# 32-wide diagonal blocks, both tiles' inverses made together, a router in portions and scatters that skip rows

## The chip, the cores and the metric

The kernel runs on one core of a Trainium2 chip, in one launch. The metric is device time in microseconds (us): 2548.16 us before the change, the median of three runs (2547.45 to 2553.89).

The core has five engines that work side by side, each through its own list of instructions: PE (TensorE, matrix products), DVE (VectorE), ACT (ScalarE), POOL (GpSimd) and SP (SyncE, which here only issues DMAs). They meet at semaphores alone. PE's products land in eight PSUM banks.

## The reference, cut to what matters

One layer of a hybrid encoder on 2048 tokens of 1024 values, all float32. A gated DeltaNet with 4 heads of 128 and a convolution branch share one input projection and one output projection; a mixture of experts follows (top group of 4, then top 2 of its 8 experts), and a last RMSNorm.

```python
# gated DeltaNet, chunks of 64 tokens, per head
a_mat = where(strict, beta * (kc @ kc^T) * decay, 0)           # strictly lower
rhs   = concat([beta * vc, beta * exp(gc) * kc])
sol   = triangular_solve(a_mat + eye, rhs, lower, unit_diagonal)
def step(S, inp):                                              # one chunk after the other
    v_new = u_i - w_i @ S
    o_i   = q_i @ S + qk_i @ v_new
    S     = S * gl_i + k_i^T @ v_new
...
# mixture of experts: sort the 4096 (token, expert) pairs by expert, then
y   = (silu(xb @ w_gate[e]) * (xb @ w_up[e])) @ w_down[e]      # in blocks of slots
out = zeros.at[tok_s].add(y[dest] * w_s)
```

## The kernel before, in words

Four passes follow one another, and all engines meet between them.

**Pass 1, the DeltaNet (`deltanet_pass`, 0 to 985 us).** The tokens go in 8 groups of 256, each of two tiles of 128. A group's turn has two kinds of work on PE. One is the chain of this group: `prepare` for tile 0 and 1 (decays, the Gram matrices, A), the solution of I + A, and the step of the state. The other is the input projection of the next group, cut into units of four matrix products ("fill", `quarters`; L420, L432, L445), which PE is given between the steps of the chain. The turn before group 0 has only the projection; in the last group the fill is part of the convolution branch's projection (`glu_eighths`, L462). The order of the instructions is written out by hand for each engine; `Signal.after` makes an engine wait for a count of another's steps. Groups 1 to 4 run in a loop on the chip, the others are written out.

The inverse of I + A (128 x 128 for each tile and head) is built from its diagonal blocks up. POOL masks A down to diagonal blocks of 16 (L1109), DVE folds them into rows of 16 columns (`base_rows`, L916), and SP moves the rows by DMA into `base_blocks` (`sol`, L380), where a partition holds a block of 16 rows of all four heads: 8 partitions for a tile, 16 in all. There DVE substitutes row by row (`base_inverse`, L930 and L933, 14 steps of two operations) and makes the transposed copy (L936). SP brings both back, `base_inverse_rows` and `base_inverseT_rows` (L385); POOL takes them from the identity (L1123) and spreads them into `inverse` (T_) and `inverseT` (M) of a tile (L1127). PE then merges blocks to pairs: level 16 (L538, L554, L557, with a masked A from POOL, L1117, a copy by ACT and two subtractions by DVE), level 32 (L570, L578, L580) and level 64 (L587, L593). After these come the solution itself (L599), and with `v_new` the output (L604) and the state's update (L608). `solve` does all of that for tile 0 and then for tile 1, with one unit of fill between steps.

At the end of a group's turn DVE and ACT finish what the next group needs: the short convolution of its q, k and v (`convolve`, L851 and L854) and one SiLU over all of it (L781). Then PE can begin the next `prepare(0)` (L490).

**Pass 2** (985 to 1545 us) is the convolution branch, the output projection and the router's logits. **Pass 3** (to 1580 us, `router_pass`) sorts the pairs: DVE makes one-hot matrices of token and block, PE multiplies them (L1807), and DVE writes a table of rows (`slot_entries`, two columns). **Pass 4** (to the end, `expert_pass`) runs 78 blocks of 64 slots: POOL gathers the block's rows and the sums so far by indirect DMAs, PE does the three products (L1948, L1960), DVE adds and norms, and POOL scatters the sums (`store_sums`, L2146) and the normed rows (`store_normed`, L2152) by the same column of the table. A token has two blocks; the second one's normed row is the output.

## Time and profile before

| | |
|---|---|
| median of the three runs | 2548.16 us |
| the profiled execution: its own time, its span | 2557.54 us, 2555.7 us |
| busy, share of the span: PE, DVE, ACT, POOL | 91%, 55%, 27%, 17% |
| the chain that ended last: PE, DVE, ACT, issue, DMA | 79%, 10%, 4%, 3%, 3% |
| moved by hardware queue q1, by POOL's software queue q0 | 274.44 MB, 82.86 MB |

The span reaches from the first to the last instruction. A busy engine is not yet the one that decides: busy shares are means over passes with different limits. The timeline lists an engine's work in order of time; in brackets stands how long the engine was idle before an instruction and what released it. PEclk is TensorE's granted clock, 1.00 being 2.4 GHz and half of it 1.2 GHz. An f32 product leaves two records in the trace, so a unit of four products counts x8 there; the lists of instructions below count it x4.

### The profile page before, as it was taken

How to read it: one execution, taken by the hardware profiler on the slowest of the kernel's cores; microseconds unless marked ns; L12 is line 12 of the kernel's file. 1: busy time of each engine (PE TensorE's matmuls, PEld its weight loads, DVE VectorE, ACT ScalarE, POOL GpSimd, SP SyncE). 2: the span in 40 equal slices, each digit the busy share in tenths (PEclk: the TensorE clock that was granted, in tenths of full speed). 3: DMA queues.
4: the chain of work that ended last, by engine and by line, in shares of the span. 5: the costliest groups of instructions: out<-in, count | busy, mean ns of one | idle time of the engine just before them, and what ended most of it. 6: DMA issues, size and time to landing. Idle time of an engine off the chain costs nothing.

```text
span 2555.7 us, 42202 instructions
## 1 busy us (share of the span) xinstructions
PE 2326.9 (91%) x14304; PEld 1624.2 (64%) x14305; DVE 1412.8 (55%) x3508; ACT 697.3 (27%) x1717; POOL 433.5 (17%) x423
## 2 busy tenths in 40 slices
PE   7989898998989668999999884999999999989997
PEld 6878787787978556677677452555555555545554
DVE  3557565665656566999889925333333333333333
ACT  2322313133232312222222120222222223222222
POOL 0102010110201010000000001323333333323332
PEclk9989898998989767999999886999999999999999
DMA  5001000000000401121121126594967874899654
GB/s 182 20 1 29 27 3 28 2 29 1 29 27 3 160 1 36 53 81 71 60 74 58 58 91 263 202 415 152 354 252 304 337 303 153 325 417 393 262 202 155
DMA packets 100954, 358.66 MB, mean 140 GB/s; under 512 B 18032, under 2 KB 32496, under 8 KB 84464
## 3 DMA queue, kind: packets, MB, share of 16 engines
q1 hardware_dynamic: 75568, 274.44, 28.1%
q0 software_dynamic: 25280, 82.86, 9.0%
q8 instruction: 60, 0.98, 0.2%
q14 instruction: 46, 0.38, 0.0%
HBM read 291.72 MB, written 63.96 MB: 139 GB/s over the span
## 4 chain that ended last, share of the span: by engine, by line
PE 79%; DVE 10%; ACT 4%; issue 3%; DMA 3%; SPq 0%; POOL 0%; DVEq 0%; ACTq 0%; POOLq 0%
PE bank L1948 22%; PE bank L432 12%; PE bank L1960 10%; PE bank L1299 7%; PE bank L1334 7%; DVE conv_out L1490 3%; PE bank L445 3%; PE bank L420 2%; PE bank L1935 2%; DMA expert_w<-in_w_up 2%; PE bank L1956 2%; PE bank L1364 1%; DVE conv_out L1044 1%; PE bank L1292 1%; ACT qkv L781 1%
## 5 line engine op out<-in xcount | busy, mean ns | idle before, releaser
L1948 PE MATMUL bank<-expert_w,gathered_T 128*64 128x256 f32 x4992 | 578.0, 385 | 16.9 <-DMA expert_w<-in_w_up 10.6
L1948 PEld LDWEIGHTS bank<-expert_w,gathered_T 128*64 128x64 f32 x4992 | 355.9, 138 | 237.8 <-issue 63.5
L432 PE MATMUL bank<-hT,mixer_weights 128*128 128x256 f32 x1536 | 354.8, 385 | 0.0
L432 PEld LDWEIGHTS bank<-hT,mixer_weights 128*128 128x128 f32 x1536 | 288.9, 193 | 37.6
L1960 PE MATMUL bank<-expert_w,hidden_T 128*64 128x512 f32 x1248 | 298.2, 598 | 0.0
L2071 DVE COPY gate_rows<-bank 128x128 f32<-128x128 f32 x156 | 45.5, 292 | 321.5 <-ACT sigmoid_gate L2010 321.5
L1299 PE MATMUL bank<-hT,mixer_weights 128*128 128x256 f32 x896 | 198.2, 383 | 0.8 <-ACT hT L1387 0.7
L1490 DVE SCALAR_TENSOR_TENSOR conv_out<-glu,dw_taps,conv_out 128x256 f32<-128x256 f32 x480 | 192.9, 490 | 0.0
L1299 PEld LDWEIGHTS bank<-hT,mixer_weights 128*128 128x128 f32 x896 | 172.0, 192 | 25.5 <-ACT hT L1387 1.6
L2152 POOL DMA_INDIRECT out<-normed_sums,entries_store x78 | 77.9, 999 | 560.6 <-DVE normed_sums L2066 551.0
L1490 DVE SCALAR_TENSOR_TENSOR conv_out<-qkv,dw_taps,conv_out 128x256 f32<-128x256 f32 x420 | 169.2, 491 | 0.0
L1960 PEld LDWEIGHTS bank<-expert_w,hidden_T 128*64 128x64 f32 x1248 | 82.7, 136 | 109.8 <-issue 89.1
L2010 ACT ACTIVATE sigmoid_gate<-bank 128x128 f32<-128x128 f32 x156 | 43.2, 277 | 390.9 <-PE bank L1948 390.9
L1334 PE MATMUL bank<-mixer_weights,y_dn_columns 128*128 128x512 f32 x256 | 122.6, 624 | 12.9 <-issue 9.0
L854 DVE SCALAR_TENSOR_TENSOR qkv<-u_raw,conv_taps,qkv 128x256 f32<-128x256 f32 x288 | 123.0, 486 | 0.3
L1334 PE MATMUL bank<-mixer_weights,y_cf_columns 128*128 128x512 f32 x256 | 115.1, 592 | 0.0
L1817 POOL IOTA count_down<- 128x8 f32 x1 | 0.1, 143 | 608.6 <-DVEq L2255 608.6
L445 PE MATMUL bank<-mixer_weights,hT 128*128 128x320 f32 x256 | 102.6, 547 | 0.0
L1102 POOL TENSOR_TENSOR decay_upper<-decay_upper,consts 128x512 f32<-128x512 f32 x16 | 20.3, 1271 | 477.6 <-ACT decay_upper L727 477.6
L1334 PEld LDWEIGHTS bank<-mixer_weights,y_dn_columns 128*128 128x128 f32 x256 | 50.6, 201 | 73.1 <-issue 68.8
L2002 ACT ACTIVATE square_junk<-sum_rows 128x512 f32<-128x512 f32 x78 | 49.1, 630 | 170.7 <-DVE sum_rows L2060 170.7
L676 ACT ACTIVATE u_raw<-bank 128x512 f32<-128x512 f32 x48 | 28.7, 598 | 234.0 <-PE bank L432 234.0
(311 smaller groups left out, 3341.5 us busy)
## 6 DMA issues: line engine op xcount, KB each, us to landing
expert_w<-in_w_gate SPq DMA_DIRECT2D x64, 1024.0 KB
expert_w<-in_w_up SPq DMA_DIRECT2D x64, 1024.0 KB
expert_w<-in_w_down SPq DMA_DIRECT2D x64, 1024.0 KB
x_group<-in_x SPq DMA_DIRECT2D x16, 1024.0 KB, 5.9
residual<-in_x SPq DMA_DIRECT2D x8, 1024.0 KB, 9.4
x_rows<-x_mixed SPq DMA_DIRECT2D x8, 1024.0 KB, 5.1
h_rows<-h_ffn SPq DMA_DIRECT2D x8, 1024.0 KB, 6.7
mixer_weights<-in_w_in SPq DMA_DIRECT2D x3, 2048.0 KB, 16.6
```

What stands on the lines that cost most here:

```text
L420: ins = eng.matmul(dst[:, j * BA_TAIL:(j + 1) * BA_TAIL], hT[:, k, j * P:(j + 1) * P], w_sb[:, k, 4 * DN - Z_TAIL:DN_COLS], start=(k == 0) ...
L432: ins = eng.matmul(dst[:, (q // 2) * G_TOK:(q // 2 + 1) * G_TOK], w_sb[:, k, c * P:(c + 1) * P], hT[:, k, :], start=(k == 0), stop=(k == K ...
L445: ins = eng.matmul(dst[:, 0:Z_HEAD], hT[:, k, j * P:(j + 1) * P], w_sb[:, k, 3 * DN:3 * DN + Z_HEAD], start=(k == 0), stop=(k == KD - 1))
L854: eng.scalar_tensor_tensor(out=dst[:, c, :], in0=src, scalar=w, in1=dst[:, c, :], op0=ALU.mult, op1=ALU.add).then_inc(conv.sem, 1)
L1299: ins = eng.matmul(ring[b][:, part * G_TOK:(part + 1) * G_TOK], w_cf[:, k, c * P:(c + 1) * P], hT[:, k, :], start=(k == 0), stop=(k == KD ...
L1334: ins = eng.matmul(outb[half][:, :], y[:, k % CB, j * P:(j + 1) * P], w_o[:, k, half * HALF:(half + 1) * HALF], start=(k == 0), stop=(k == ...
L1490: ins = eng.scalar_tensor_tensor(out=dst[:, b, :], in0=src[:, b, tap:tap + G_TOK], scalar=w, in1=dst[:, b, :], op0=ALU.mult, op1=ALU.add)
L1935: ins = eng.transpose(bX[c // 2][:, c % 2 * P:(c % 2 + 1) * P], x_near[:, c::KC], ident)
L1948: ins = eng.matmul(bGU[part][q * TOK:(q + 1) * TOK, 0:2 * COLS], xT[:, c, j * TOK:(j + 1) * TOK], wgu[half][:, :, k, at:at + COLS], start= ...
L1956: eng.transpose(bH[part][:, 0:P], ha[part][:, :], ident).then_inc(hT_full.sem, 1)
L1960: ins = eng.matmul(bY[q * TOK:(q + 1) * TOK, :], haT[part][:, j * TOK:(j + 1) * TOK], wd[half][:, 2 * j + part, q * ROW:(q + 1) * ROW], st ...
L2152: eng.indirect_dma_start(out=out, out_offset=rows_of(e_s[k]), in_=out_rows[k][:, :], in_offset=None) \
```

## The change

**Blocks of 32.** `BASE` is 32, so merge level 16 goes: its three sets of products on PE, ACT's copy, DVE's two subtractions, POOL's mask. The substitution now has 30 steps of two operations. A partition holds one block of one head: 32 partitions, 4 for a tile and head. As a tile's heads no longer share a partition, each DMA moves one tile and one head: 8 in, 8 back for `inverse` and 8 back for `inverseT`, where there were 2, 2 and 2. POOL spreads both tiles in one go (`expand`).

**Both inverses first.** M and T_ are kept for each tile. PE makes all merges of both tiles (`inverses`) before the first solution (`solved`), and starts them when POOL has spread all four. DVE's and ACT's orders follow.

PE's instructions in a turn, from the end of `prepare(1)` to the middle of the first merges. Before:

```order
L420 MATMUL bank<-mixer_weights,hT 128x200 x16
L432 MATMUL bank<-hT,mixer_weights 128x256 x48
L521 MATMUL bank<-consts,qkv 128x128 x4
L525 MATMUL bank<-consts,qkv 128x128 x4
L432 MATMUL bank<-hT,mixer_weights 128x256 x4
L538 MATMUL bank<-inverseT,a_level 128x64 x4
L545 MATMUL bank<-state,qkv 128x128 x4
L548 MATMUL bank<-state,qkv 128x128 x4
L432 MATMUL bank<-hT,mixer_weights 128x256 x4
L554 MATMUL bank<-x_level,inverse 128x64 x4
L557 MATMUL bank<-inverse,x_level 128x64 x4
L432 MATMUL bank<-hT,mixer_weights 128x256 x4
```

After:

```order
L514 MATMUL bank<-consts,qkv 128x128 x4
L518 MATMUL bank<-consts,qkv 128x128 x4
L411 MATMUL bank<-mixer_weights,hT 128x200 x16
L423 MATMUL bank<-hT,mixer_weights 128x256 x4
L530 MATMUL bank<-state,qkv 128x128 x4
L534 MATMUL bank<-state,qkv 128x128 x4
L423 MATMUL bank<-hT,mixer_weights 128x256 x60
L541 MATMUL bank<-inverseT,a_mat 32x32 x16
L423 MATMUL bank<-hT,mixer_weights 128x256 x8
```

The state's products (L545, L548; now L530, L534) come ahead of the merges, 60 products of fill stand in one run ahead of the first merge, and that first merge is level 32 of both tiles (L541).

PE's end of the turn after the change, from tile 0's output on (L609) to tile 1's output (L609, L615) and the transposition of the finished rows (L463):

```order
L436 MATMUL bank<-mixer_weights,hT 128x320 x2
L609 MATMUL bank<-v_new,qk_decayed 128x128 x4
L615 MATMUL bank<-v_scaled,k_rows 128x128 x4
L436 MATMUL bank<-mixer_weights,hT 128x320 x4
L530 MATMUL bank<-state,qkv 128x128 x4
L534 MATMUL bank<-state,qkv 128x128 x4
L436 MATMUL bank<-mixer_weights,hT 128x320 x4
L600 MATMUL bank<-solve_rhs,inverseT 128x128 x4
L436 MATMUL bank<-mixer_weights,hT 128x320 x4
L609 MATMUL bank<-v_new,qk_decayed 128x128 x4
L615 MATMUL bank<-v_scaled,k_rows 128x128 x4
L463 MATMUL bank<-consts,y_rows 128x128 x4
```

Tile 1's output now stands last of the products, and no fill follows it.

DVE's instructions after the change, from the state's update of tile 0 (L1022) to the decay of the state for tile 1 (L998); the last convolutions of the turn come behind them:

```order
L1022 TENSOR_TENSOR state<-state,bank 128x512
L982 TENSOR_TENSOR v_scaled<-bank,row_factors 128x512
L1028 TENSOR_TENSOR o_rows<-o_rows,bank 128x512
L1030 TENSOR_TENSOR o_rows<-o_rows,row_factors 128x512
L987 TENSOR_TENSOR solve_rhs<-bank,row_factors 128x512
L990 TENSOR_TENSOR solve_rhs<-v_scaled,solve_rhs 128x512
L1034 TENSOR_REDUCE o_sumsq<-v_new 128x4
L871 SCALAR_TENSOR_TENSOR x_group<-x_group,x_rstd,norm_mix_rows 128x1024
L1044 TENSOR_TENSOR y_rows<-o_rows,o_rstd 128x512
L1047 TENSOR_TENSOR y_rows<-y_rows,conv_out 128x512
L996 TENSOR_TENSOR o_rows<-bank,decays 128x512
L998 TENSOR_TENSOR state<-state,decays 128x512
```

Twelve operations of the state steps and of the norm stand ahead of the last convolutions; before, these were spread between the merges.

**The last group's weights.** The load of the output projection's weights (`w_out`) moves on SP's queue from ahead of the block DMAs to behind them. Before:

```order
L366 DMA mixer_weights<-in_w_in 128x8x256 x4
L352 DMA x_group<-in_x 128x2x1024
L373 DMA mixer_weights<-in_w_out 128x1024 x8
L389 DMA y_dnT<-y_columns 128x4x256
L380 DMA base_blocks<-base_rows 8x16x64 x2
L385 DMA base_inverse_rows<-base_blocks 128x1x64 x2
L385 DMA base_inverseT_rows<-base_blocksT 128x1x64 x2
```

After:

```order
L353 DMA mixer_weights<-in_w_in 128x8x256 x4
L339 DMA x_group<-in_x 128x2x1024
L380 DMA y_dnT<-y_columns 128x4x256
L366 DMA base_blocks<-base_rows 4x32x32 x8
L373 DMA base_inverse_rows<-base_blocks 128x1x32 x8
L373 DMA base_inverseT_rows<-base_blocksT 128x1x32 x8
L377 DMA mixer_weights<-in_w_out 128x1024 x8
```

The other weight load (`in_w_in`) stays where it was.

**Router and scatters.** The one-hot matrices are made in four portions of 8 chunks, so PE starts its products after the first. The table gets two more columns: rows nobody reads are marked beyond the bounds, and the scatters check bounds. So a pad is not stored, nor the sum of a token's second block, nor the normed row of its first. The load of the last norm's weights moves from the experts' SP list into the router's.

The diff, cut to its core:

```diff
-BASE_L = 4
+BASE_L = 5
-    sol, solT = [sb(n, [2 * N_BASE, BASE, H, BASE]) for n in ("base_blocks", "base_blocksT")]
+    N_SOL = 2 * H * N_BASE
+    sol, solT = [sb(n, [N_SOL, BASE, BASE]) for n in ("base_blocks", "base_blocksT")]
...
                 for j in range(2):
                     reduced.after(eng, it.g * 2 + j)
-                    eng.dma_start(sol[j * N_BASE:(j + 1) * N_BASE, :, :, :].rearrange("b r h c -> b (r h c)"),
-                                  rows_A[:, j, :]).then_inc(base_in.sem, 16)
+                    for h in range(H):
+                        at = (j * H + h) * N_BASE
+                        eng.dma_start(sol[at:at + N_BASE, :, :].rearrange("b r c -> b (r c)"),
+                                      rows_A[:, j, h * BASE:(h + 1) * BASE]).then_inc(base_in.sem, 16)
                 for rows, blocks, k in ((rows_N, sol, sol_steps.per - 1), (rows_NT, solT, sol_steps.per)):
                     sol_steps.after(eng, it.g, k)
                     for j in range(2):
-                        eng.dma_start(rows[:, j, :], blocks[j * N_BASE:(j + 1) * N_BASE, :, :, :]
-                                      .rearrange("b r h c -> b (r h c)")).then_inc(rows_in.sem, 16)
+                        for h in range(H):
+                            at = (j * H + h) * N_BASE
+                            eng.dma_start(rows[:, j, h * BASE:(h + 1) * BASE], blocks[at:at + N_BASE, :, :]
+                                          .rearrange("b r c -> b (r c)")).then_inc(rows_in.sem, 16)
+            if not it.fill:
+                for k in range(KD):
+                    eng.dma_start(env["w_o"][:, k, :], env["w_out"][k * P:(k + 1) * P, :]).then_inc(env["w_o_in"], 16)
...
+        def inverses(it, fill):
+            g, T1 = it.g, it.g * 2 + 1
...
+            expanded.after(eng, g, 2)
+            settle()
+            for j in range(2):
+                mid_x(j)
+            fill(2)
+            expanded.after(eng, g)
...
+            for j in range(2):
+                x_copied.after(eng, g, 2 * j + 2)
+                settle()
+                mid_d(j)
+            fill(2)
+            for j in range(2):
+                inv.after(eng, g, 4 * j + 4)
+                settle()
+                last_x(j)
+            fill(2)
+            for j in range(2):
+                x_copied.after(eng, g, 5 + j)
+                settle()
+                last_d(j)
+            fill(2)
...
-                for _ in range(13):
-                    fill()
-                solve(it, 0, fill)
-                solve(it, 1, fill)
+                key_value_transposes(it, 0)
+                fill(2)
+                state_products(it, 0)
+                fill(15 if it.fill else 14)
+                inverses(it, fill)
+                solved(it, 0)
+                fill(1)
+                key_value_transposes(it, 1)
+                fill(1)
+                outputs(it, 0)
+                fill(2)
+                state_products(it, 1)
+                fill(2)
+                solved(it, 1)
+                fill(2)
+                outputs(it, 1)
...
+            if it.chain:
+                y_transpose(it, it.g, 0)
...
+        for k in range(CH // OH_CH):
+            cs = slice(k * OH_CH, (k + 1) * OH_CH)
+            op("oh_tok", eng.tensor_tensor(oh_tok[:, cs, :], mid(tok64[:, :], OH_CH), bcast(tf[:, cs], TOK), ALU.is_equal))
+            op(f"oh_b{k}", eng.tensor_tensor(oh_blk[:, cs, :], mid(blk64[:, :], OH_CH), bcast(bf[:, cs], NB), ALU.is_equal))
...
-            eng.indirect_dma_start(out=x_rows, out_offset=rows_of(e_s[k]), in_=y[k][:, :], in_offset=None) \
+            eng.indirect_dma_start(out=x_rows, out_offset=rows_of(e_s[k], 2), in_=y[k][:, :], in_offset=None,
+                                   bounds_check=SEQ * PARTS - 1, oob_is_err=False) \
                 .then_inc(sums_out[k].sem, 16)
```

## Rows read from the trace of the kernel before

**Rows 1.** Windows: bounds, length, engines' busy us (count), PEclk, DMA share, GB/s.

```profile
197.70:306.90 109.20, 99.78 (x643) 86.59 (x642) 70.12 (x152) 32.09 (x61) 14.45 (x13) 0.92 0.06 17
...
1580.00:2555.70 975.70, 939.43 (x6870) 514.58 (x6870) 352.19 (x1096) 275.87 (x937) 310.39 (x316) 0.98 0.72 278
```

**Rows 2.** Timeline of PE, group 1: start, length, line, operation, count, idle.

```profile
202.47 5.58 PE L420 MATMUL bank<-mixer_weights,hT 128*128 128x200 f32 x32
207.89 20.88 PE L432 MATMUL bank<-hT,mixer_weights 128*128 128x256 f32 x96
...
231.21 1.00 PE L538 MATMUL bank<-inverseT,a_level 128*128 128x64 f32 x8
...
244.41 0.68 PE L587 MATMUL bank<-inverseT,a_mat 64*64 64x64 f32 x8
...
290.70 1.88 PE L604 MATMUL bank<-v_new,qk_decayed 128*128 128x128 f32 x8 [2.14 <-ACT v_new L763]
...
297.45 1.84 PE L490 MATMUL bank<-consts,qk_squares 128*128 128x1 f32 x16
```

**Rows 3.** Timeline of DVE, the same group, around the substitution.

```profile
206.92 1.02 DVE L916 TENSOR_REDUCE base_rows<-a_level 128x64 f32<-128x512 f32 x1 [0.86 <-POOL a_level L1109]
...
210.46 0.25 DVE L930 TENSOR_TENSOR base_update<-base_blocks 16x56 f32<-16x56 f32 x1 [0.86 <-DMA base_blocks<-base_rows]
...
215.40 0.38 DVE L930 TENSOR_TENSOR base_update<-base_blocks 16x224 f32<-16x224 f32 x1
...
220.03 0.20 DVE L933 TENSOR_TENSOR base_blocks<-base_blocks,base_update 16x56 f32<-16x56 f32 x1
220.26 1.03 DVE L936 COPY base_blocksT<-base_blocks 16x1024 f32<-16x1024 f32 x1
```

**Rows 4.** Timeline of SP's queue (SPq) and of POOL, same stretch.

```profile
220.26 1.33 SPq L385 DMA_DIRECT2D base_inverse_rows<-base_blocks  x2
221.71 1.26 SPq L385 DMA_DIRECT2D base_inverseT_rows<-base_blocksT  x2
...
224.89 0.83 POOL L1123 TENSOR_TENSOR base_inverseT_rows<-base_identity,base_inverseT_rows 128x128 f32<-128x128 f32 x1 [15.60 <-DMA base_inverseT_rows<-base_blocksT]
...
226.27 1.31 POOL L1127 TENSOR_TENSOR inverseT<-base_inverseT_rows,consts 128x512 f32<-128x512 f32 x1
```

**Rows 5.** DMA, 220 to 225: busy tenths by slice; queue's packets, MB, share.

```profile
DMA  0000000000001332334444323333335333210000
...
q1 hardware_dynamic: 544, 0.13, 20.7%
```

**Rows 6.** Lines, 70 to 860: operation, shapes, count, busy us, mean ns.

```profile
L854 DVE SCALAR_TENSOR_TENSOR qkv<-u_raw,conv_taps,qkv 128x256 f32<-128x256 f32 x252 | 108.2, 487 | 0.3
...
L781 ACT ACTIVATE qkv<-qkv 128x3072 f32<-128x3072 f32 x8 | 22.1, 2763 | 0.1
...
L998 DVE TENSOR_TENSOR state<-state,bank 128x512 f32<-128x512 f32 x14 | 9.5, 682 | 5.2 <-PE bank L608 5.2
```

**Rows 7.** Timelines of DVE and PE in the last group.

```profile
880.91 0.24 DVE L930 TENSOR_TENSOR base_update<-base_blocks 16x56 f32<-16x56 f32 x1 [10.30 <-DMA base_blocks<-base_rows]
...
984.85 0.23 DVE L1565 TENSOR_SCALAR mean_weights<-consts 128x128 f32<-128x128 f32 x1 [5.15 <-SPq L2255]
...
897.43 1.94 PE L538 MATMUL bank<-inverseT,a_level 128*128 128x64 f32 x8 [19.08 <-POOL inverseT L1127]
```

**Rows 8.** Timelines of PE and DVE in the router and after.

```profile
1564.41 7.21 PE L1807 MATMUL bank<-r_block_onehot,r_token_values 128*64 128x100 f32 x128 [13.45 <-DVE r_block_onehot L1767]
...
1562.54 3.55 DVE L1767 TENSOR_TENSOR r_block_onehot<-r_block_slot,r_bf 128x1600 f32<-128x1600 f32 x2
...
1571.67 0.26 DVE L1782 COPY r_found<-bank 128x100 f32<-128x100 f32 x1 [4.63 <-PE bank L1807]
...
1578.04 0.21 DVE L2042 COPY entries_gather<-slot_entries 128x1 int32<-128x1 int32 x2 [3.50 <-DMA norm_final_rows<-in_norm_final]
```

**Rows 9.** Waits of PE, 1575 to end: waited for, us, times, longest.

```profile
PE bank L1948 <- DMA expert_w<-in_w_up: 10.6, 3, 6.0
```

More of the change, by code:

```diff
@@ L370, in body @@
             load_x(it.g + 2)
-            if not it.fill:
-                for k in range(KD):
-                    eng.dma_start(env["w_o"][:, k, :], env["w_out"][k * P:(k + 1) * P, :]).then_inc(env["w_o_in"], 16)
             if it.y_before:
@@ L507, in prepare @@
                 qk_d.after(eng, T - 1)
+            else:
+                ktok_in.after(eng, T - 1)
             for h in range(H):
@@ L597, in solve, with solved, outputs @@
+        def solved(it, j):
+            T = it.g * 2 + j
+            inv.after(eng, it.g, 9 + j)
             rhs.after(eng, T)
             for h in range(H):
-                ins = eng.matmul(B3[:, h, :], M[:, h, :], R[:, h, :], start=True, stop=True)
+                ins = eng.matmul(B3[:, h, :], M[j][:, h, :], R[:, h, :], start=True, stop=True)
             ins.then_inc(vhat_full.sem, 1)
-            fill()
+        def outputs(it, j):
+            T = it.g * 2 + j
+            if j == 1:
+                o_sum.after(eng, T - 1, 1)
@@ L605, in solve @@
             ins.then_inc(o2_full.sem, 1)
+            if j == 0:
+                inv.after(eng, it.g)
             vd_in.after(eng, T)
@@ L609, in solve, with fill @@
             ins.then_inc(ds_full.sem, 1)
-            fill()
         def body(it):
             quarter = quarters(it) if it.fill else glu_eighths(it)
-            fill = lambda: next(quarter, None)
+            def fill(n):
+                for _ in range(n):
+                    next(quarter, None)
             if it.chain:
@@ L798, in body @@
                     gate_exps(it.g + 1)
-                for b in range(3):
+                for b in range(4):
                     take(it, f"c{b}")
-                if not it.fill:
-                    take_glu(it, 0)
-                solve(it, 0)
-                solve(it, 1)
+                    if not it.fill and b < 2:
+                        take_glu(it, b)
+                for j in range(2):
+                    take_mid_x(it, j)
+                take(it, "c4")
+                for j in range(2):
+                    take_last_x(it, j)
+                norm(it.g + 2)
+                take_new(it, 0)
+                take(it, "c5")
+                if not it.fill:
+                    take_glu(it, 2)
+                take_keys(it, 1)
+                take(it, "z0")
+                output_norm(it, 0)
+                if it.fill:
+                    silu(it)
+                take_new(it, 1)
+                if it.fill:
+                    after_silu(it)
+                else:
+                    take_glu(it, 3)
+                take(it, "z1")
+                output_norm(it, 1)
+                take_y(it, 0)
                 return
@@ L1068, in body @@
                 convolve(it, 1, 0)
-                solve(it, 0)
-                solve(it, 1)
+                if not it.fill:
+                    conv_ops(12)
+                for j in range(2):
+                    mid_level(it, j)
+                convolve(it, 1, 1)
+                convolve(it, 2, 0)
+                if not it.fill:
+                    glu_part(it, 1)
+                    conv_ops(6)
+                for j in range(2):
+                    last_level(it, j)
+                convolve(it, 2, 1)
+                convolve(it, 3, 0)
+                if not it.fill:
+                    conv_ops(4)
+                decayed(it, 0)
+                convolve(it, 3, 1)
+                convolve(it, 4, 0)
+                if not it.fill:
+                    conv_ops(4)
+                new_state(it, 0)
+                scaled_values(it, 1)
+                output_sum(it, 0)
+                right_side(it, 1)
+                output_sumsq(it, 0)
+                normed(it.g + 2, (0,))
+                output_rows(it, 0)
+                from_state(it, 1)
+                convolve(it, 4, 1)
+                convolve(it, 5, 0)
+                convolve(it, 5, 1)
+                decayed(it, 1)
+                normed(it.g + 2, (1,))
+                new_state(it, 1)
+                output_sum(it, 1)
+                output_sumsq(it, 1)
+                output_rows(it, 1)
                 if not it.fill:
@@ L1635, in router_pass @@
     found = sb("r_found", [P, NB])
+    later = sb("r_later_visit", [P, CH])
+    mark, row0 = [sb(f"r_mark{k}", [P, NB]) for k in range(2)], sb("r_row", [P, NB])
     zero_rows = sb("r_zero_rows", [P, D])
```

432 lines of the change are left out of this document (193 added, 239 removed).

## The prediction, on record before the changed kernel ran

> **What bounds the kernel now.** I read the stages by window first. In a steady turn of pass 1 PE is busy 99.8 of 109.2 us, at PEclk 0.92; in the expert pass 939.4 of 975.7 [rows 1]. So PE sets the time nearly everywhere, and whatever a change takes off PE counts only if nothing else in the turn takes its place. Next came PE's timeline of one turn: the projection begins at 202.47, the first merge at 231.21 with no idle time ahead of it, and the only longer idle ahead of the state steps is 2.14 us before tile 1's output at 290.70; the next `prepare` begins at 297.45 [rows 2]. The chain that makes the 16-wide inverses runs beside this: DVE's second reduction ends at 207.94 (206.92 + 1.02), the substitution begins at 210.46, its last step ends at 220.23 [rows 3], SP issues four DMAs from 220.26, POOL begins on the rows at 224.89 and on the first spread at 226.27 [rows 4]. The first tile is thus spread at 227.6, nearer than 4 us to PE's arrival. The question is what happens when this chain gets longer and PE's list still waits at one place for all of it.
>
> **The substitution.** 28 operations on 4480 elements a partition take 9.8 us (210.46 to 220.23). The rows of 56 and 224 elements (0.20 and 0.38) give 1.07 ns an element [rows 3], so 0.18 us is left for each operation. Now there are 60 operations and 9920 elements: 10.7 + 10.6 = 21.3 us, 11.5 more. That the partitions are twice as many I take to cost nothing, since a row of 128 partitions, 512 elements in 0.68 us [rows 6], is no slower an element.
>
> **The block DMAs.** Before, the rows back are 4 DMAs in which one side has 8 partitions. SP needs 1.33 us and 1.26 us to issue a pair [rows 4], 0.65 each; the data moves from 221.5 to 224.5 (slices 13 to 36 [rows 5]), 1.2 us after the last step and 0.4 before POOL begins. The queue's 544 packets are 4 times 128 rows and 8 more, one more for each partition of the narrow side, and the busy share reaches 4 tenths and never passes half of the 16 engines [rows 5]; I read this as 8 engines. 20.7% of 16 engines in 5 us are 16.6 us, or 30 ns a packet. Now there are 16 DMAs of 128 rows with 4 partitions on the narrow side. On 4 engines that is 33 packets on each, at 27 to 30 ns about 0.9 us, more than the issue: 1.2 + 16 x 0.9 + 0.4 = 16.0 us from the last step to POOL, where it was 4.7 (220.23 to 224.89). If the issue alone sets it, 16 x 0.65 and the same ends make 12.1. If four engines take 44 ns a packet (3.0 us of wall time for 68 packets on each of eight), it is 24.9. I take 16.0, as the packet's own row is the nearest. Of the DMAs in, four are now left behind the second reduction where it was one: three more, 0.65 to 0.9 each, 2.2 us.
>
> The Trainium skill ("DMA: Bandwidth & Descriptors", section "Why a DMA increments its semaphore by 16 and not by 1") says that a hardware-issued DMA runs on the largest number of engines up to 16 that divides the slowest dimension of both sides. The 136 packets of a DMA before agree with 8; by that rule the new ones run on 4 and the return is the 16.0, and if they stayed on 8 it would be the 12.1.
>
> **When the first merge can start.** From the second reduction's end R: 4.7 (2.5 before, 2.2 more), 21.3, 16.0, POOL's two subtractions of twice the columns (1.45) and two spreads at 1.31 [rows 4]: R + 46.0, in this turn 254.0. Call it T. PE gets there earlier: before, 28.7 us lie between 202.47 and 231.21; now three more units of fill (12 take 20.88, so 1.74 each [rows 2]) and the state's products (1.9, twice half of the 1.88 that the same shape takes at the lower clock) come first: 238.4. So PE waits some 15.6 us where it did not wait.
>
> **From T to the next turn.** PE has, up to tile 0's output, 10 units (17.4), eight merges at about 0.68 (5.4), solution, transpositions and outputs (3.9): T + 26.8. Then DVE sets the end, since its list puts eleven operations of 512 elements (0.68 each, 7.5), one of 1024 (1.4) and ten convolution operations (0.487, 4.9) ahead of the SiLU: T + 40.6. SiLU 2.76 [rows 6], ACT's copy of `v_new` 0.5 (a sixth of SiLU's elements), tile 1's two sets of products at the lower clock, 3.8, as at 290.70, and the transposition: T + 48.4 = 302.4 is the next `prepare`. PE has no fill left in the last of it and waits about 8 us, where it waited 2.14. The next turn starts 4.9 us late, and 1.1 more by my count since DVE and ACT still hold tile 1's output norm when PE begins. Merge level 16, gone, takes 5 us off PE, ACT's copies and DVE's subtractions, but all of it inside these waits: it buys nothing. Seven turns (groups 0 to 6) at 6.0: **+42 us**. Bounds: 3.9 a turn less, 8.9 more by the DMAs; and 5 either way for the order after T, where the clock alone can cost 2: the first merge after 19.08 idle takes 1.94, and 1.00 in the steady turn [rows 2, 7].
>
> **The last group.** DVE waits 10.30 us for its blocks (from 870.6, its second reduction's end, to 880.91), PE 19.08 us for the first merge, and pass 2 begins at 984.85 on DVE [rows 7]. With the 4 MB of `w_out` behind the block DMAs, the blocks can be there 4.7 after the reduction, and I add one for the other load: 876.4. Then 21.3, 16.0 and 4.1: T is 917.8, 20 us later than the merge before. But both inverses are then done at once, and a unit of fill is half as large here: 48.4 less SiLU (2.8), the ten convolution operations (4.9) and half of ten units (8.7) leave 32 to the end of tile 1's output. Its norm is five operations of 512 elements on DVE (3.4) with ACT's steps between them, which I put at twice that: 10. Then come 36 convolution operations that stand behind it (17.5), and the pass ends at 977.3, or 978 with the meeting: **-7 us**, -13 to +3. What covers the load is the second pass, which needs the weights only later.
>
> **Router and start of the experts.** DVE's one-hot matrices end at 1566.1, PE's product of them at 1571.6, having begun at 1564.41 and lasted 7.21 [rows 8]. In four portions a quarter of it (1.8) is left behind DVE's end, which comes 1.2 later for the added operations: -2.4. Seven small operations on the table add 1.3. The 3.50 us of waiting for the norm's weights at 1578.04 go, nearly all: **-4.5** together, 0 to -6.
>
> **Scatters.** PE waits 10.6 us for expert weights in three places [rows 9]. Each of the two scatters moves 78 x 128 rows of 2 KB, 20.4 MB; 8.4 MB are read by somebody. 24 MB less of some 272 MB in this pass (278 GB/s over 975.7 us [rows 1]) leave room, but PE is already at 96%: **-3**, 0 to -10.6. POOL's longer check is covered, being busy 310 of 975.7.
>
> **Sum.** Against the profiled execution's own 2557.54 us (span 2555.7): +42 - 7 - 4.5 - 3 = +27.5. It lies 9.4 above the median of the three; the steps are differences, so I put them on the median, 2548.16: **2576 us**.
>
> **Rivals.** 1. *The return is bound by SP's issue* (12.1): 3.9 less in each of 8 turns, -31, so 2545, about the time before. For it: the engines' share in the slices stays below 5 tenths, so they weren't full [rows 5]. Against: twice the packets for the bytes. 2. *The inverses stay hidden, PE the bound; faster.* If the return of the rows took about what it took (4.7), T would be 242.7, PE would wait only 4 us, and each of 8 turns would gain 11.3 on the forecast: 2576 - 90 = 2486. The same side is reached if DVE's list after T is shorter than I sum it: from 7 us a turn on. It decides where the return is below about 12 us. For it: idle time on the engines of the DMAs, 5 us less PE work. Against: 16 issues at 0.65 already fill 10.4. 3. *Four engines are slower still*, or the lower clock lasts through the merges: 8.9 a turn more, 2647. For it: the 3.0 us of wall time; PE's 1.94 after the wait [rows 7]. Against: the packets' own time is 30 ns. 4. That the change does not do what it says: the skipped rows or the portions may win nothing, worth 7.5 us; that is inside the ranges of the others.
>
> **How the numbers follow.** What counts as no change is 0.3%, 7.6 us. The forecast has 0.44, with a range of its own of 2557 to 2597, all but 0.02 of it slower. Rival 1 has 0.22: 0.10 same, 0.08 faster, 0.04 slower. Rival 2 has 0.17, all faster; rival 3 0.17, all slower. Faster 0.25, same 0.12, slower 0.63. The range leaves out the far half of rivals 2 and 3: 2505 to 2635.
>
> **What would show it.** In the changed profile: `base_update` to the last step 21 us; 16 DMAs back over some 14 us and POOL beginning 16 us after the last step; PE idle 15 us ahead of the first merge, released by POOL's spread; SiLU ending 43 us after T and PE idle ahead of the last outputs of a turn; a turn of 115 us. If POOL begins within 12 us, or the wait ahead of the merges is under 8 us, the forecast is wrong on the DMAs; if it is as said and the turn is still shorter than 109, the sum after T is wrong; if the experts' pass falls by over 10 us, the scatters were worth more than PE's waits show.

## The result: 0.6% faster, where slower was forecast

In eleven runs of each kernel the changed one took 2539.07 us (2534.17 to 2541.68), the kernel before 2551.93 (2546.79 to 2562.66). The ratio is 0.9943 with a 95% interval of 0.9929 to 0.9957: 14.5 us less. The forecast was 2576 us, with a chance of 0.63 for slower. The time lies inside the range of 2505 to 2635, but the direction was wrong.

The two profiled executions differ by more than that, 2555.7 to 2532.5 us of span, because the one of before is 5.6 us above its median and the one of after 4.7 below its own, so they show where time moved, and the ratios show how much.

I split both profiles where a turn of pass 1 begins (the first products of `prepare(0)`), at the first instruction of pass 2 on DVE, and at the first table entry that the experts take. The windows of before, with the columns of [rows 1]: the seven turns of groups 0 to 6, one of them, the last group, and the experts:

```profile
77.30:850.60 773.30, 706.70 (x4476) 614.27 (x4477) 474.37 (x1061) 222.94 (x423) 106.53 (x84) 0.91 0.06 16
406.40:523.10 116.70, 104.22 (x641) 91.00 (x640) 69.22 (x152) 32.22 (x61) 14.30 (x12) 0.88 0.06 16
850.60:984.80 134.20, 86.79 (x517) 73.69 (x515) 80.72 (x166) 28.81 (x65) 13.98 (x12) 0.70 0.23 80
1578.04:2555.70 977.66, 939.43 (x6870) 514.58 (x6870) 352.46 (x1099) 275.87 (x937) 311.12 (x316) 0.98 0.72 278
```

The same of the kernel after; here the single turn is the one that the steps below go through:

```profile
78.20:857.00 778.80, 640.68 (x4141) 568.41 (x4142) 503.15 (x1256) 219.45 (x409) 79.68 (x70) 0.88 0.07 18
186.70:299.10 112.40, 91.64 (x594) 81.15 (x593) 72.66 (x181) 31.54 (x59) 11.38 (x10) 0.88 0.07 19
857.00:976.70 119.70, 65.07 (x469) 58.17 (x468) 87.27 (x197) 28.52 (x63) 11.38 (x10) 0.73 0.28 91
1564.04:2532.50 968.46, 935.44 (x6870) 512.84 (x6870) 352.55 (x1099) 276.55 (x938) 314.35 (x316) 0.99 0.66 256
```

The seven turns took 773.3 us and take 778.8: a turn went from 110.5 to 111.2 us, where +6.0 was forecast. PE is busy 91.5 us in a turn in place of 101.0. Of these 9.4 us, 6.1 are the three sets of products of merge level 16 (42.8 us over the seven turns); the rest is not taken apart. The turn did not get shorter by any of it. The last group fell from 134.2 to 119.7, the experts from 977.7 to 968.5. Router and start of the experts gave 4.6 (1547.15 to 1578.04 before, 1537.72 to 1564.04 after, from the router's first products to the first entry), pass 2 some 1.3. So pass 1 got 8 us shorter in this pair, all of it in its last group, and the rest is behind it. The profiles of e1 and e2 below, which have the two kinds of pass 1 as well, show the same for the last group (134.0 and 117.9 us) and a larger loss in the turns (110.1 and 111.6).

The steps of one turn, timelines of DVE, of SP's queue, of POOL, of PE and of ACT, to be held beside [rows 2 to 4]:

```profile
207.46 1.04 DVE L955 TENSOR_REDUCE base_rows<-a_base 128x128 f32<-128x512 f32 x1 [0.89 <-POOL a_base L1168]
...
212.72 0.19 DVE L969 TENSOR_TENSOR base_update<-base_blocks 32x30 f32<-32x30 f32 x1 [0.58 <-DMA base_blocks<-base_rows]
...
234.09 1.05 DVE L975 COPY base_blocksT<-base_blocks 32x1024 f32<-32x1024 f32 x1
...
234.08 5.35 SPq L373 DMA_DIRECT2D base_inverse_rows<-base_blocks  x8
239.99 5.35 SPq L373 DMA_DIRECT2D base_inverseT_rows<-base_blocksT  x8
...
247.43 0.72 POOL L1176 TENSOR_TENSOR base_inverseT_rows<-base_identity,base_inverseT_rows 128x256 f32<-128x256 f32 x1 [40.00 <-DMA base_inverseT_rows<-base_blocksT]
...
248.78 2.49 POOL L1182 TENSOR_TENSOR inverseT<-base_inverseT_rows,consts 128x512 f32<-128x512 f32 x2
...
251.41 1.06 PE L541 MATMUL bank<-inverseT,a_mat 32*32 32x32 f32 x32 [11.66 <-POOL inverseT L1182]
...
295.07 2.05 PE L609 MATMUL bank<-v_new,qk_decayed 128*128 128x128 f32 x8 [7.68 <-ACT v_new L782]
...
299.10 1.84 PE L478 MATMUL bank<-consts,qk_squares 128*128 128x1 f32 x16
...
291.68 2.76 ACT L798 ACTIVATE qkv<-qkv 128x3072 f32<-128x3072 f32 x1 [6.46 <-DVE qkv L893]
```

Second reduction to substitution 4.2 us (208.50 to 212.72; forecast 4.7). Substitution 21.3 (to 234.05; forecast 21.3). Return of the rows 13.4 (to 247.43; forecast 16.0). Spread to PE's first merge 4.0, at 251.41. PE waited 11.66 us for it (forecast 15.6). SiLU ends at 294.44, 43 us after the first merge could start (forecast 43.4), PE waits 7.68 for tile 1's `v_new` (forecast about 8), and the next turn starts at 299.10, 47.7 us after it (forecast 48.4). The chain that the forecast drew is the chain that runs. Over the seven turns the return is 12.8 to 13.3 us, 13.0 in the mean, and from the second reduction to the next turn it is 88.8 to 90.6. What makes the turns differ is the stretch ahead of that reduction, 19.4 to 24.0 us.

The DMA view of the return, in 40 slices from 234 to 248, answers [rows 5]:

```profile
DMA  0000112211112111213101122111121112211000
...
q1 hardware_dynamic: 2112, 0.26, 15.7%
```

2112 packets are 16 times 128 rows and 4 more. 15.7% of 16 engines in 14 us are 35 us, or 16.7 ns a packet, where a packet of twice the bytes took 30 [rows 5].

PE's waits, columns as in [rows 9]: in the seven turns, and for the experts' weights:

```profile
PE bank L541 <- POOL inverseT L1182: 77.0, 7, 11.7
PE bank L609 <- ACT v_new L782: 53.5, 7, 7.7
...
PE bank L2023 <- DMA expert_w<-in_w_up: 4.6, 2, 2.7
```

11.0 us a turn for the inverses and 7.6 for tile 1's `v_new`. The wait for weights, 10.6 before [rows 9], is 4.6.

The last group, DVE and PE, to [rows 7]:

```profile
883.86 0.19 DVE L969 TENSOR_TENSOR base_update<-base_blocks 32x30 f32<-32x30 f32 x1 [3.59 <-DMA base_blocks<-base_rows]
...
976.73 0.23 DVE L1619 TENSOR_SCALAR mean_weights<-consts 128x128 f32<-128x128 f32 x1 [1.01 <-DVEq L2334]
...
922.32 1.07 PE L541 MATMUL bank<-inverseT,a_mat 32*32 32x32 f32 x32 [28.75 <-POOL inverseT L1182]
```

DVE waits 3.59 us for its blocks (10.30 before). PE waits longer than before for the inverses, 28.75 us (19.08), and the pass still ends sooner.

Router and start of the experts, to [rows 8]:

```profile
1557.94 1.59 PE L1882 MATMUL bank<-r_block_onehot,r_token_values 128*64 128x100 f32 x32 [1.12 <-DVE r_token_values L1832]
...
1559.58 0.26 DVE L1847 COPY r_found<-bank 128x100 f32<-128x100 f32 x1 [0.76 <-PE bank L1882]
...
1564.04 0.21 DVE L2117 COPY entries_gather<-slot_entries 128x1 int32<-128x1 int32 x2 [0.29 <-issue]
```

A quarter of the products is left behind DVE's portions, and the wait of 3.50 us for the norm's weights is gone.

### The profile page after: what moved, and what is told of

Read it like the earlier page. It is cut to its first block, busy times and chain, and to the rows that moved or that the text cites. A ratio compares the mean times of both kernels' runs of the same rounds, so it can differ in the third digit from the quotient of the medians.

```text
span 2532.5 us, 41937 instructions
## 1 busy us (share of the span) xinstructions
PE 2234.2 (88%) x13920; PEld 1560.0 (62%) x13921; DVE 1449.9 (57%) x3751; ACT 693.4 (27%) x1701; POOL 407.3 (16%) x407
## 4 chain that ended last, share of the span: by engine, by line
PE 67%; DVE 14%; issue 10%; DMA 3%; SPq 2%; ACT 2%; POOL 1%; DVEq 0%; POOLq 0%; ACTq 0%
PE bank L2023 22%; PE bank L2035 10%; PE bank L1388 7%; PE bank L423 6%; PE bank L1353 5%; DVE conv_out L1544 4%; PE bank L2010 2%; DVE base_blocks L972 2%; DVE base_update L969 2%; PE bank L2031 2%; SPq L373 1%; DMA expert_w<-in_w_up 1%; PE bank L436 1%; PE bank L1418 1%; PE bank L1346 1%
## 5 line engine op out<-in xcount | busy, mean ns | idle before, releaser
L423 PEld LDWEIGHTS bank<-hT,mixer_weights 128*128 128x128 f32 x1536 | 298.3, 196 | 42.9
L1353 PEld LDWEIGHTS bank<-hT,mixer_weights 128*128 128x128 f32 x896 | 171.1, 191 | 24.6 <-ACT hT L1441 1.1
L1388 PE MATMUL bank<-mixer_weights,y_dn_columns 128*128 128x512 f32 x256 | 123.0, 626 | 12.9 <-issue 9.3
L541 PE MATMUL bank<-inverseT,a_mat 32*32 32x32 f32 x256 | 8.5, 236 | 105.7 <-POOL inverseT L1182 105.7
```

What stands on the lines that cost most here:

```text
L423: ins = eng.matmul(dst[:, (q // 2) * G_TOK:(q // 2 + 1) * G_TOK], w_sb[:, k, c * P:(c + 1) * P], hT[:, k, :], start=(k == 0), stop=(k == K ...
L1353: ins = eng.matmul(ring[b][:, part * G_TOK:(part + 1) * G_TOK], w_cf[:, k, c * P:(c + 1) * P], hT[:, k, :], start=(k == 0), stop=(k == KD ...
L1388: ins = eng.matmul(outb[half][:, :], y[:, k % CB, j * P:(j + 1) * P], w_o[:, k, half * HALF:(half + 1) * HALF], start=(k == 0), stop=(k == ...
```

## The experiments

All times stand beside runs of the kernel before on the same chip (2548.58 us for e1 to e4, 2550.39 for e5 to e8, 2548.33 for e9 to e11, 2554.39 for e12); ratios are to it. "Turn" is the mean of the seven turns, from the start of group 0's to group 7's; turns and waits are those of each kernel's one profiled execution.

| kernel | us | ratio (95%) | turn | PE's wait for inverses, for `v_new`, a turn |
|---|---|---|---|---|
| before | 2551.93 | 1 | 110.5 | – |
| after | 2539.07 | 0.9943 (0.9929 to 0.9957) | 111.2 | 11.0, 7.6 |
| e1 new router and experts | 2540.72 | 0.9951 (0.9934 to 0.9968) | 110.1 | – |
| e2 new pass 1 | 2550.32 | 1.0008 (0.9995 to 1.0022) | 111.6 | 11.0, 7.6 |
| e3 weights ahead | 2542.05 | 0.9972 (0.9957 to 0.9987) | 111.7 | 11.3, 7.6 |
| e4 store all rows | 2545.35 | 0.9978 (0.9967 to 0.9990) | 111.7 | 11.2, 7.6 |
| e5 two queues | 2512.88 | 0.9858 (0.9838 to 0.9878) | 108.1 | 7.7, 7.6 |
| e6 SiLU sooner | 2517.96 | 0.9877 (0.9856 to 0.9897) | 108.9 | 14.9, 2.3 |
| e7 half the steps | (pass 1 only) | – | 98.3 | 1.0, 7.6 |
| e8 e5 and e6 | 2518.45 | 0.9877 (0.9857 to 0.9897) | 108.9 | 14.9, 2.3 |
| e9 e6, after POOL | 2493.78 | 0.9774 (0.9744 to 0.9804) | 105.5 | 11.4, 2.3 |
| e10 e9 and e5 | 2468.64 | 0.9690 (0.9666 to 0.9713) | 101.7 | 8.3, 2.3 |
| e11 `v_new` first | 2477.16 | 0.9714 (0.9691 to 0.9737) | 102.4 | 8.2, 2.5 (decayed copy) |
| e12 decay first | 2469.07 | 0.9670 (0.9651 to 0.9690) | 101.4 | 8.1, 2.2 (next squares) |

### Which half of the change pays: e1, e2

e1 has `router_pass` and `expert_pass` of after in the kernel before, e2 `deltanet_pass` of after in it (the edit in words):

```diff
 # e1, e2
-deltanet_pass, router_pass, expert_pass: all of after
+e1: deltanet_pass of before, router_pass and expert_pass of after
+e2: deltanet_pass of after, router_pass and expert_pass of before
```

> Pass 1 of the kernel before, router and experts of the changed one. Theory 1 (the two profiles taken apart by pass: router -4.6 us, experts -9.2, pass 2 -1.3, pass 1 -8.1): the router and the scatters alone give 13 to 15 us, some 2538 us where the kernel before has 2552, ratio 0.994 to 0.995; PE's wait for expert weights falls from 10.6 to about 5 us. Rival (the profiled execution of the kernel before was one of its slower ones, so the passes' differences are too large): at most 6 us, ratio 0.998 or nearer to 1.

> Pass 1 of the changed kernel, router and experts of the kernel before: the complement. Theory 1: -8 us in pass 1 on the profile, made of +6 over the turns of groups 0 to 6 and -14 in the last group; against the medians, where the kernel before lies 5.6 us below its profiled execution, between -8 and 0, ratio 0.997 to 1.000. Rival (the recorded forecast's sum was right for the turns and the gain is all elsewhere): +20 us or more, ratio 1.008.

Router and experts alone give 12.5 us (0.49%), pass 1 alone nothing that can be told from no change: between -1.3 and +5.6 us. Multiplied they make 0.9959, just beyond the upper end of the whole's interval (0.9957) and well inside their own. PE's wait for expert weights is 5.3 us in e1. Both come out near theory 1, a little short of it: 12.5 where it had 13 to 15, and 1.0008 where it had at most 1.000. The rivals are farther off: 6 us at most for e1, and the forecast's +20 or more for pass 1. The 8 us that the pair of profiles gives to pass 1 do not stand against the medians: there its last group pays for its turns and no more.

### The last group's weights: e3

```diff
+            if not it.fill:
+                for k in range(KD):
+                    eng.dma_start(env["w_o"][:, k, :], ...)      # ahead of the block DMAs again
```

> The changed kernel with the load of w_out back ahead of the block DMAs in the last group. Theory 1: DVE waits some 10 us for its blocks in the last group, as in the kernel before, where the changed kernel waits 3.6; pass 1 ends 6 to 9 us later, about 2546 us. Rival (the last group gains because both inverses are made at once and little fill is left, whatever the loads do): pass 1 ends within 2 us of the changed kernel's.

The first step of the last group's substitution, DVE:

```profile
894.08 0.19 DVE L969 TENSOR_TENSOR base_update<-base_blocks 32x30 f32<-32x30 f32 x1 [8.98 <-DMA base_blocks<-base_rows]
```

The wait is 8.98 in place of 3.59, the last group 125.4 us in place of 119.7, and the ratio 0.9972 in place of 0.9943. So the rival falls, and of the last group's 14.5 us some 5.7 are the load's place; about 8.8 come with the rest of pass 1's change and are not taken apart further.

### What the skipped rows are worth: e4

```diff
-out_offset=rows_of(e_s[k], 2), ..., bounds_check=SEQ * PARTS - 1, oob_is_err=False)
+out_offset=rows_of(e_s[k]), ...)
```

> The changed kernel with scatters that store every row, as the kernel before did. Theory 1 (fewer bytes, so the expert weights arrive sooner): PE's wait for expert weights is back near 10.6 us from 4.6, the time 5 to 8 us longer, about 2546 us. Rival (the experts are shorter because they begin with other clocks and a shorter first gather): under 2 us, PE's wait for weights stays near 5.

The experts from the first entry to the end (windows), and PE's wait for their weights:

```profile
1568.90:2544.70 975.80, 937.79 (x6870) 513.82 (x6870) 352.21 (x1099) 276.75 (x938) 311.43 (x316) 0.98 0.72 279
...
PE bank L2023 <- DMA expert_w<-in_w_up: 9.4, 2, 5.5
```

975.8 us where the changed kernel has 968.5: 7.3 us, of which 4.8 are the waits and 2.4 PE's busy time, lower in the changed kernel (935.44 and 937.79, at PEclk 0.99 and 0.98); why it is lower no run shows. Theory 1 holds: the ratio is 0.9978 where the changed kernel has 0.9943.

### What bounds the return: e5

ACT issues the eight DMAs of `inverseT`, between its copies of c2 and c3 (and SP no longer does; that part of the edit is left out here):

```diff
                 for b in range(4):
+                    if b == 3:
+                        bring_back(eng, it, rows_NT, solT, sol_steps.per)
                     take(it, f"c{b}")
```

> The changed kernel with the eight DMAs that bring back inverseT issued by ACT (between its third and fourth copies of the projection) instead of SP, so that two queues issue at once. Theory 2 (the return of 13.4 us from the last step to POOL is SP's issue, 16 at 0.67): POOL begins some 8 us after the last step, PE's wait ahead of the first merge falls from 11 to about 6 us, a turn from 111.2 to 106, the time by about 40 us to 2500. Rival A (the four engines are the limit, wholly): POOL begins where it began, no change. Between them (the engines limit at the packets' own time, 33 x 16.7 ns = 0.55 us a DMA): POOL begins at 10.4, 3 us less a turn, -24.

POOL's beginning on the rows and PE's first merge, in group 1's turn:

```profile
242.25 0.72 POOL L1180 TENSOR_TENSOR base_inverseT_rows<-base_identity,base_inverseT_rows 128x256 f32<-128x256 f32 x1 [36.04 <-DMA base_inverseT_rows<-base_blocksT]
...
246.24 1.06 PE L543 MATMUL bank<-inverseT,a_mat 32*32 32x32 f32 x32 [7.81 <-POOL inverseT L1186]
```

The last step ends at 232.85, so the return is 9.4 us in this turn, 4.0 less, and PE waits 3.9 less. Over the seven turns the return is 9.8 in the mean (9.4 to 10.4), 3.2 less, and the turn gains 3.1. That is nearest to the case between the theories (10.4, 3 us a turn); theory 2's 8 us and 5 a turn did not come. The issues, and the two queues from 234.5 to 241.5:

```profile
233.96 6.30 ACTq L334 DMA_DIRECT2D base_inverseT_rows<-base_blocksT  x8
...
232.87 6.10 SPq L334 DMA_DIRECT2D base_inverse_rows<-base_blocks  x8
...
q1 hardware_dynamic: 1003, 0.12, 12.9%
q10 hardware_dynamic: 1002, 0.12, 12.4%
```

25.3% of 16 engines are 4.05: four engines, all busy, at 14 ns a packet. Each queue now needs 0.76 or 0.79 us for an issue in place of 0.67. With one queue it is 19.1% from 235.5 to 246.5, three of four. So in the changed kernel SP's issue (0.67 us each) is the bound, and the four engines stand right behind it.

### What the substitution costs: e7

```diff
-            for k in range(1, BASE - 1):
+            for k in range(1, BASE // 2):
```

> The changed kernel with only the first 15 of the 30 substitution steps, so the inverses are incomplete; read pass 1 alone, since the experts' blocks follow the values. 30 operations and some 4960 elements less, 10.7 us. Theory 4 (the chain of the inverse sets the turn, PE waits for it 11 us): the first merge begins 10.7 us sooner, the wait is near 0.5, a turn is 100 to 101 us where it is 111.2. Rival (PE's products or DVE's own load, 73 of 111 us, take over before that): a turn of 105 or more.

```profile
80.00:767.90 687.90, 619.37 (x4141) 551.06 (x4142) 437.50 (x1046) 219.00 (x409) 79.83 (x70) 0.93 0.08 20
```

The columns are those of [rows 1]. The turn is 98.3 us, 12.9 less for 10.7 us of steps, with PEclk at 0.93 in place of 0.88 and a wait of 1.0 for the inverses. Theory 4 holds and its rival falls: the chain of the inverse sets the turn. That the turn gains 2.2 more than the steps goes with the higher clock, and is not taken apart. The inverses are incomplete here, so only pass 1 of one execution is read. Rival 2 of the prediction had the same chain 11.3 us shorter, through a shorter return, and so a turn of 103.9 (115.2 - 11.3).

### DVE's list and POOL: e6, e8, e9, e10

e6 moves convolution parts forward (the edit condensed; `...` stands for the parts taken out between the merges):

```diff
-                convolve(it, 0, 0); convolve(it, 0, 1); convolve(it, 1, 0)
+                for b in range(4):
+                    convolve(it, b, 0); convolve(it, b, 1)
                 for j in range(2):
                     mid_level(it, j)
...
                 output_sumsq(it, 0)
-                normed(it.g + 2, (0,)); output_rows(it, 0); from_state(it, 1)
-                convolve(it, 4, 1); convolve(it, 5, 0); convolve(it, 5, 1)
+                convolve(it, 5, 0); convolve(it, 5, 1)
+                output_rows(it, 0); from_state(it, 1); normed(it.g + 2, (0,))
```

> The changed kernel with DVE's list in another order: eight of the twelve convolution parts ahead of the merges, where DVE waits 15.9 us, and the last two ahead of tile 0's output norm and tile 1's state products; nothing is added or left out. Theory 3 (DVE's list sets SiLU and so the turn's end): SiLU begins 4 to 5 us sooner, PE's wait of 7.6 us ahead of tile 1's output falls to about 3, a turn is 4.5 us shorter, the time some 32 us, 2507. Rival (the next turn begins when DVE has finished tile 1's output norm, which the move does not shorten): 1 us a turn or less.

> Two queues for the return and DVE's list in the new order together. Theories 2 and 3 together: the gains stand at different places of the turn and add, 9 to 10 us a turn, about 102; the time 2465 to 2475, below both kernels. Rival (either takes the other's cover: with the merges sooner, DVE is not through with the early convolution parts): no better than the better of the two alone by over 10 us.

In e6 the wait for `v_new` fell by 5.3 us a turn, as theory 3 said, but the wait for the inverses rose by 3.9, and the turn gained 2.3 where 4.5 were forecast. e8, with the rows back sooner, gained nothing on e6 and stays behind e5 alone (0.9877 and 0.9858): the gains did not add, as its rival said. POOL's first subtraction, e6:

```profile
248.67 4.07 POOL L1171 TENSOR_TENSOR base_inverseT_rows<-base_identity,base_inverseT_rows 128x256 f32<-128x256 f32 x1 [39.85 <-DMA base_inverseT_rows<-base_blocksT]
```

and e8, with the DVE group that runs into it:

```profile
244.71 7.93 POOL L1175 TENSOR_TENSOR base_inverseT_rows<-base_identity,base_inverseT_rows 128x256 f32<-128x256 f32 x1 [35.98 <-DMA base_inverseT_rows<-base_blocksT]
...
249.60 2.46 DVE L897 SCALAR_TENSOR_TENSOR qkv<-u_raw,conv_taps,qkv 128x256 f32<-128x256 f32 x6
```

The operation takes 0.72 us in the changed kernel and 4.07 and 7.93 here; in both it ends 0.6 us after DVE's last convolution (in e8 249.60 + 2.46). e9 keeps e6's order at the end of the turn, has six parts ahead of the merges in place of eight, and lets DVE wait for POOL's spreads before the last three of these; e10 adds the second queue. The wait, as against the changed kernel:

```diff
                 convolve(it, 1, 0)
+                if it.fill:
+                    expanded.after(eng, it.g)
+                convolve(it, 1, 1); convolve(it, 2, 0); convolve(it, 2, 1)
                 for j in range(2):
                     mid_level(it, j)
```

> SiLU sooner, as in the reordered kernel, but DVE waits for POOL's spreads before it goes on with three more convolution parts ahead of the merges (one return queue, as in the changed kernel). Theory 5 (in the reordered kernel POOL's first subtraction, 4.07 us where it takes 0.72 alone, was held up by DVE's convolutions, and that ate the gain): POOL's first subtraction is back at 0.72, PE's wait ahead of the first merge at 11 us from 14.5, the wait ahead of tile 1's output at 2.3; a turn is 105.5 to 106.5 (108.9 in the reordered kernel, 111.2 in the changed one), about 2500 us. Rival (the start of the next turn is set by DVE's end of tile 1's norm): a turn of 108 to 109, no gain over the reordered kernel.

> The same with two queues for the return. Theories 2 and 5: the gains add once POOL is not held up: POOL begins 9.4 us after the last step, PE waits 7.8 ahead of the first merge and 2.3 ahead of the last outputs, a turn of 102 to 103, 2470 to 2480 us. Rival (the clock: PE is idle less often but the same products run, and 91 of 102 us busy leaves no room): 104 or more.

POOL's first subtraction over e9's turns (lines: count, busy us, mean ns):

```profile
L1178 POOL TENSOR_TENSOR base_inverseT_rows<-base_identity,base_inverseT_rows 128x256 f32<-128x256 f32 x7 | 5.0, 717 | 276.9 <-DMA base_inverseT_rows<-base_blocksT 276.9
```

717 ns again; the turn fell to 105.5, and with the second queue to 101.7:

```profile
80.00:791.70 711.70, 626.81 (x4140) 552.51 (x4141) 504.06 (x1255) 218.73 (x409) 79.66 (x70) 0.92 0.07 20
```

Theory 5 holds, and the rivals of e9 and e10 fall. e10 is 3.1% faster than the kernel before and some 2.5% faster than the changed one.

### The next wait in line: e11, e12

e11 copies tile 1's `v_new` ahead of SiLU, e12 also puts its decay first:

```diff
 # e11, ACT
-silu(it); take_new(it, 1); after_silu(it)
+take_new(it, 1); silu(it, False); after_silu(it)
 # e12, DVE
                 convolve(it, 5, 1)
+                decayed(it, 1)
                 output_rows(it, 0); from_state(it, 1); normed(it.g + 2, (0,))
-                decayed(it, 1)
```

> The same, and ACT copies tile 1's v_new ahead of SiLU instead of behind it. Theory 6 (the wait of 2.3 us ahead of tile 1's output is v_new standing behind SiLU on ACT): that wait goes, the next turn begins when its squares are there, 1.5 us sooner: a turn of 101, about 2465 us. Rival (SiLU, which now starts later by the copy, sets the next turn either way): within 0.5 us a turn of the kernel without this edit.

> The kernel that copies tile 1's v_new first, with DVE's decay of it moved from behind tile 0's output norm and the next group's norm to right behind the last convolution part. Theory 7 (in the kernel before this one the wait of 2.3 us only moved, from v_new on ACT to its decayed copy on DVE, 2.5 us): both waits go, the turn falls to 101 us or less, the time to 2455 to 2465, the lowest of all. Rival (the next turn waits for SiLU, the table load and the squares, which these edits do not shorten): a turn of 101.5 to 103, within 0.3% of the kernel with two queues and the new list (2468.64).

The wait of e11 ahead of the state's product, and that of e12 ahead of the next `prepare`:

```profile
280.31 2.08 PE L617 MATMUL bank<-v_scaled,k_rows 128*128 128x128 f32 x8 [2.52 <-DVE v_scaled L1022]
```

```profile
277.99 3.38 PE L480 MATMUL bank<-consts,qk_squares 128*128 128x1 f32 x16 [2.24 <-ACT qk_squares L738]
```

In e11 the wait only moved, to DVE's decayed copy (2.52 us), and the kernel gained nothing on e10: its turn is 0.7 us longer, a little beyond the rival's 0.5, and not SiLU but that copy is what PE waits for. In e12 the wait moved on to the squares that ACT makes behind SiLU and a table load (2.24 in the turn shown; in four of the seven turns the trace names no releaser), and the time cannot be told from e10's (0.9670 and 0.9690, with intervals that overlap). Theory 7's 2455 to 2465 did not come, and its rival's reason did: in e12 SiLU, its table load and the squares end the turn.

## Why the prediction was wrong, point by point

- **The turns, +42.** Mechanism right, sizes off. Forecast 115.2 us a turn against 109.2; measured 111.2 against 110.5, or +5.5 for seven turns. 1.3 a turn of the error is the base: I took one turn's 109.2 for seven that run from 106.2 to 116.7, the three longest at PEclk 0.88. 4.0 is the sum itself, and the failed step in it is "at 27 to 30 ns about 0.9 us, more than the issue". A 128-byte packet took 16.7 ns, so a DMA's 33 packets are 0.55 us, and SP's issue, 0.67, is the bound. The return is 13.0 in the mean, between the 16.0 that I took and the 12.1 of rival 1: 3.0 of the 4.0. Of the rest, 0.5 is the DMAs in and 1.3 what follows the first merge (47.1 in the mean, forecast 48.4). Against these, the second reduction ended 21.7 us after the turn's start in the mean, where I had 20.8 (19.7 and 1.1).
- **The 1.1 for the start of the turn.** I put it down to DVE and ACT holding tile 1's output norm. In the turn shown it is 2.1 (21.8 against 19.7), and the trace has another reason: the same products of `prepare` ran longer. In the turn shown the two `prepare` take 17.1 us on PE (186.74 to 203.89) where they took 14.2 (188.24 to 202.47), with no more idle between them. One set of its products, before and after:

```profile
200.69 1.06 PE L505 MATMUL bank<-qkv 128*128 128x128 f32 x8
...
201.16 1.91 PE L493 MATMUL bank<-qkv 128*128 128x128 f32 x8
```

PEclk up to the second reduction is 1.00 in that turn of before and 0.84 after, where PE had just waited 7.6 us ahead of tile 1's output.

- **The direction.** No single term turns it. With 13.0 for the return the forecast would have been +6.5, still slower; the base takes 9 off that, and the last group and the scatters were worth more than I gave them.
- **The rule on engines.** By the rule in the Trainium skill ("DMA: Bandwidth & Descriptors", section "Why a DMA increments its semaphore by 16 and not by 1") a DMA between 4 and 128 partitions runs on four engines, and the 2112 packets and e5's 25.3% agree. The rule held; what my sum had wrong was the price of a packet.
- **Rival 1** named what bounds the return, with 31 us and 0.22. Its 2545 lies near the measured time partly by luck: the return gave 3.0 of its 3.9 us a turn, and the base, the last group and the scatters gave the rest. **Rival 2** did not happen: the return was 13.0, not 4.7, and SiLU ended 43.0 us after T, about as summed (43.4). What it said of a shorter chain is borne out by e7 (10.7 shorter, 12.9 a turn), and of DVE's list after T by e9 (a turn of 105.5 with part of that list moved ahead).
- **"It buys nothing"**, of merge level 16: the turn did not get shorter, and PE now has two waits of 18.6 us in it. No run takes the level out or puts it back by itself, so this is not shown alone.
- **The last group, -7**: -14.5 in the profiles. The blocks came 4.2 after the reduction, not 5.8, the return was 13.2, not 16.0, and what follows the merge 54.4 us (922.32 to 976.73), not 60. Against these, the reduction came 22.7 us after the group's start (20.0 before), where I had no difference.
- **Router, -4.5**: -4.6.
- **Scatters, -3**: e4 shows 7.3. I priced only the waits, and too little of them: e4 puts 4.8 on them.

Against the forecast's +27.5 this makes, in the profiles, +6 for turns and start, -14.5, -1.3 for pass 2, -4.6 and -9.2: -23.

## What to carry to other kernels

Price a DMA by a packet of its own size: here half the bytes took little more than half the time (30 and 16.7 ns), and so the issue of the queue became the bound, which a second queue relieved until the four engines were full. Take the base of a repeated stage as the mean over all its turns, not one. Work taken off a busy engine pays only where no wait stands behind it, so read which engine's list stands at each wait before filling idle time with work, and look what that work holds up on another engine: here DVE's convolutions took from POOL what they gave to SiLU.

## What the runs showed of the hardware

- A packet of 256 bytes took 30 ns [rows 5], one of 128 bytes 16.7 ns with one queue issuing and 14 with two.
- An issue of one of these DMAs took SP 0.67 us alone, and 0.76 (SP) and 0.79 (ACT) when both issued.
- POOL's subtraction of 128 x 256 took 0.72 us, and 4.07 and 7.93 where DVE's convolutions ran one behind the other. The Trainium skill ("SBUF — State Buffer", section "SBUF: two separate sides") says that DVE and GpSimd share a pair of ports by an exclusive lock: a DVE operation with two inputs from SBUF, or in a 2-port mode, or a GpSimd operation, whichever starts first, has it for the whole instruction, and the other blocks fully. The convolutions read `u_raw` and `qkv`, and e9's 0.72 with DVE waiting agrees; e8's row shows POOL held not through one instruction but until the last of a train of them. That the port is the cause is the skill's account: the runs show only that POOL is held while DVE's list runs.
